# Second-half FFNs: one product of 512 columns for high weights against high and low input

**Profile.** One profiled execution on the slowest core, in us unless ns is written; L12 is line 12 of the kernel. 1 busy time (PEld: TensorE's weight loads), 2 busy tenths in 40 slices (PEclk: granted clock), 3 DMA queues, 4 the chain that ended last, 5 costly groups with the idle time before them and its releaser, 6 DMA issues.

```text
span 2507.3 us, 50416 instructions
## 1 busy us (share of the span) xinstructions
PE 2368.4 (94%) x18374; PEld 2294.9 (92%) x18374; DVE 1412.1 (56%) x1968; ACT 1178.1 (47%) x1764; POOL 557.9 (22%) x589
## 2 busy tenths in 40 slices
PE   7999999999999999989999999986999999988998
PEld 7999886799999999877899989986999999987998
DVE  6556753455545556744655555467654655464553
ACT  5445533344435436433454355456654445445552
POOL 4321000043213310000332133123432123111320
PEclk9999998899999999988999999998999999988999
DMA  5554222245545544221355445533455455532553
GB/s 208 178 186 154 99 95 90 95 156 186 177 159 172 197 142 144 92 77 68 128 181 183 165 141 194 192 122 113 156 196 197 147 195 191 195 124 69 196 197 109
DMA packets 99270, 380.31 MB, mean 152 GB/s; under 512 B 10911, under 2 KB 13087, under 8 KB 99144
## 3 DMA queue, kind: packets, MB, share of 16 engines
q1 hardware_dynamic: 99144, 378.63, 44.5%
HBM read 377.52 MB, written 3.16 MB: 152 GB/s over the span
## 4 chain that ended last, share of the span: by engine, by line
PE 64%; issue 27%; DVE 3%; POOL 2%; ACT 1%; POOLq 1%; DVEq 1%; DMA 0%; ACTq 0%; SPq 0%
PE bank L564 20%; PE bank L566 20%; PE bank L565 20%; PE bank L625 1%; PE bank L626 1%; PE bank L627 1%; POOL midlo L1964 1%; POOLq L1919 1%; ACT whi L962 0%; PE bank L582 0%; POOLq L1907 0%; DVE cv L1694 0%; DVE wlo L1356 0%; DVE xlo L1367 0%; POOL reclo L1959 0%
## 5 line engine op out<-in xcount | busy, mean ns | idle before, releaser
L1356 DVE TENSOR_TENSOR wlo<-raw,whi 128x1024 fp32r<-128x1024 f32 (+1 forms) x660 | 873.2, 1334 | 531.6 <-ACT whi L962 530.9
L564 PE MATMUL bank<-xhi,wlo 128*128 128x272 f32 (+1 forms) x3392 | 984.2, 290 | 4.4 <-DVE z L1710 3.9
L566 PE MATMUL bank<-xhi,whi 128*128 128x272 f32 (+1 forms) x3392 | 978.0, 288 | 0.0
L565 PE MATMUL bank<-xlo,whi 128*128 128x272 f32 (+1 forms) x3392 | 976.0, 288 | 0.0
L962 ACT ACTIVATE whi<-raw 128x1024 fp32r<-128x1024 f32 (+1 forms) x660 | 729.1, 1117 | 494.1 <-PE bank L566 466.1
L564 PEld LDWEIGHTS bank<-xhi,wlo 128*128 128x128 f32 x3392 | 649.8, 192 | 7.8 <-issue 5.8
L566 PEld LDWEIGHTS bank<-xhi,whi 128*128 128x128 f32 x3392 | 648.8, 191 | 0.0
L565 PEld LDWEIGHTS bank<-xlo,whi 128*128 128x128 f32 x3392 | 648.1, 191 | 0.0
L564 PE MATMUL bank<-hidhi,wlo 128*128 128x272 f32 (+1 forms) x1408 | 400.5, 284 | 0.0
L566 PE MATMUL bank<-hidhi,whi 128*128 128x272 f32 (+1 forms) x1408 | 399.5, 284 | 0.0
L565 PE MATMUL bank<-hidlo,whi 128*128 128x272 f32 (+1 forms) x1408 | 399.3, 284 | 0.0
(11 more groups left out here) (319 smaller groups left out, 2662.0 us busy)
## 6 DMA issues: line engine op xcount, KB each, us to landing
raw<-ffn_gu SPq DMA_DIRECT2D x352, 512.0 KB, 3.5
raw<-ffn_down SPq DMA_DIRECT2D x128, 704.0 KB, 4.1
raw<-mix SPq DMA_DIRECT2D x120, 512.0 KB, 3.5
raw<-rec SPq DMA_DIRECT2D x28, 512.0 KB, 3.7
raw<-kv SPq DMA_DIRECT2D x16, 512.0 KB, 4.0
raw<-att SPq DMA_DIRECT2D x16, 512.0 KB, 3.8
bias_rows<-rows SPq DMA_DIRECT2D x8, 256.0 KB, 4.3
bias<-bias_rows SPq DMA_DIRECT2D x1, 1536.0 KB, 8.0
```

Of the source, the lines that this page charges most:

```text
L564: pe.matmul(out, wlo[:, slot, w], xh(i), start=(i == 0), stop=False)
L565: pe.matmul(out, whi[:, slot, w], xl(i), start=False, stop=False)
L566: mm = pe.matmul(out, whi[:, slot, w], xh(i), start=False, stop=(i == last))
L1356: dve.tensor_tensor(wlo[:, k, 0:cols], raw[:, k, 0:cols], whi[:, k, 0:cols].bitcast(F32), ALU.subtract).then_inc(lo_made, 1)
```

**Starting point.**

| what | before |
|---|---|
| median time of 3 runs (lowest to highest) | 2515.24 us (2514.94 to 2517.25) |
| the profiled execution: time, span | 2509.26 us, 2507.3 us |
| TensorE busy, share of span | 2368.4 us, 94% |
| VectorE busy | 1412.1 us, 56% |
| ScalarE busy | 1178.1 us, 47% |
| GpSimd busy | 557.9 us, 22% |
| mean DMA rate | 152 GB/s |

**Task.**

```python
def swiglu_2(x, w_gate, w_up, w_down):
    return (jax.nn.silu(x @ w_gate) * (x @ w_up)) @ w_down

def macaron_ffn(x, pre_g, post_g, w_gate, w_up, w_down):
    h = swiglu_2(rms_norm_2(x, pre_g), w_gate, w_up, w_down)
    return x + MACARON_WEIGHT * rms_norm_2(h, post_g)
```

**Modification.** In the second half (`c > 0`), `xhi` and `xlo` become two halves of one array, as do `hidhi` and `hidlo`. `whi` meets both halves in one matmul of 2 x 256 columns: columns 0 to 255 of the bank gather whi x xhi and wlo x xhi, columns 256 to 511 whi x xlo. ScalarE copies the second half of the bank to `z` (down: to `y`), VectorE adds the first half to it, and for a pair of gate and up tiles VectorE then multiplies both by `rstd` in one instruction of 512 elements. The eighth down tile of each FFN stays as it was. The squares of `h` between stages get room of their own (`h_squares`). The first half keeps its three products.

```diff
+            def high_low(out, slot, w, both, first, last):
+                x_hi = both[:, 0, :]
+                if last:
+                    pe.matmul(out[:, 0:SEQ], wlo[:, slot, w], x_hi, start=False, stop=False)
+                mm = pe.matmul(out[:, 0:2 * SEQ], whi[:, slot, w], both, start=first, stop=last)
+                if not last:
+                    mm = pe.matmul(out[:, 0:SEQ], wlo[:, slot, w], x_hi, start=False, stop=False)
+                return mm
...
+            def low_copy(to, b, done):
+                act.wait_ge(tile_done, done)
+                act.activation(to, b[:, SEQ:2 * SEQ], ACT.Copy).then_inc(low_out, 1)
...
+                def quad(b, next_cols, begun=False, banks=(0, 1, 2, 3)):
+                    for p in range(2):
+                        i = b * 2 + p
+                        tile = b * RING + j + 2 * p
+                        split = not (begun and p == 0)
+                        low_copy(z[:, p, c:T], bank[banks[2 * p]], tile + 1)
+                        if split:
+                            split_hi(b + q + 1, 2 * p, next_cols, tile + 1)
+                        hid_high(i - 1, 1 - p)
+                        act.wait_ge(hid_lo_made, f * KF + i - 1)
+                        low_copy(z[:, 2 + p, c:T], bank[banks[2 * p + 1]], tile + 2)
+                        if split:
+                            split_hi(b + q + 1, 2 * p + 1, next_cols, tile + 2)
+                        silu(i, p)
...
-                            act.wait_ge(tile_done, done)
-                            branch_out(post, 2 * b + p, bank[4 + p], done, vcol("ffn_post", 8 * (f - 4) + 2 * b + p))
+                            m = 2 * b + p
+                            whole = m == KD - 1
+                            if whole:
+                                act.wait_ge(tile_done, done)
+                            else:
+                                low_copy(y[:, m, c:T], bank[4 + p], done)
+                                act.wait_ge(tile_read, done)
+                            branch_out(post, m, bank[4 + p] if whole else None, done, vcol("ffn_post", 8 * (f - 4) + m))
...
+                def halves_added(to, b, t):
+                    dve.wait_ge(low_out, (f - 4) * LOWS + t + 1)
+                    dve.tensor_tensor(z[:, to, c:T], bank[b][:, 0:SEQ], z[:, to, c:T], ALU.add).then_inc(tile_read, 1)
+
+                def scaled(p):
+                    dve.drain()
+                    dve.tensor_tensor(z[:, p::2, c:T], z[:, p::2, c:T],
+                                      rstd[:, c:T].unsqueeze(1).to_broadcast([P, 2, SEQ]), ALU.mult).then_inc(z_made, 1)
...
+                        elif not (last and p == 1):
+                            dve.wait_ge(low_out, m + (f - 4) * LOWS + 2 * KF + 1)
+                            dve.tensor_tensor(y[:, at_m, c:T], bank[4 + p][:, 0:SEQ].unsqueeze(1), y[:, at_m, c:T],
+                                              ALU.add).then_inc(tile_read, 1)
```

More of the change, by code:

```diff
@@ L49 @@
 FFN_TILES = 2 * KF + KD
+LOWS = FFN_TILES - 1
 def mixer_tiles():
@@ L265, in program @@
         h = at("h", [P, KD, T], F32)
-        xhi = at("xhi", [P, KD, T], F32R)
-        xlo = at("xlo", [P, KD, T], F32R)
+        x_both = at("x_both", [P, 2, KD, T], F32R)
+        xhi, xlo = x_both[:, 0, :, :], x_both[:, 1, :, :]
         consts = at("consts", [P, N_CONST], F32)
@@ L287, in program @@
         hbase = top[0]
-        hidhi = at("hidhi", [P, KF, T], F32R)
-        hidlo = at("hidlo", [P, KF, T], F32R)
+        hid_both = at("hid_both", [P, 2, KF, T], F32R)
+        hidhi, hidlo = hid_both[:, 0, :, :], hid_both[:, 1, :, :]
         ebase = top[0]
@@ L352, in program @@
         pt2 = at("pt2", [P, 2, 3 * P], F32, H)
-        assert H[0] <= ebase
+        squares_at = ebase - 4 * T * 4
+        assert H[0] <= squares_at
+        h_squares = at("h_squares", [P, 4, T], F32, [squares_at])
         bank = [ctx.enter_context(nc.psum_tensor(f"bank{i}", [P, 512], F32)) for i in range(8)]
@@ L393, in program @@
         silu_made = sem("silu_made")
+        z_made, low_out = sem("z_made"), sem("low_out")
         hid_made, hid_hi_made, hid_lo_made = sem("hid_made"), sem("hid_hi_made"), sem("hid_lo_made")
@@ L556, in _, with wide_product @@
         def _(pe):
+            def high_low(out, slot, w, both, first, last):
[6 more added lines that the diff above has]
+                return mm
+            def wide_product(out, parts, both, waits=None):
+                last = len(parts) - 1
+                for i, (slot, tile) in enumerate(parts):
+                    if waits:
+                        waits(i)
+                    mm = high_low(out, slot, slice(tile * P, tile * P + P), both(i), i == 0, i == last)
+                mm.then_inc(tile_done, 1)
             def split_product(out, parts, xh, xl, waits=None, signal_half=False):
@@ L615, in t_wide, with first_tiles @@
                 return t.shape[2] == T
-            def first_tiles(q, group, src, c, ready, norm=None):
+            def first_tiles(q, group, src, c, ready, norm=None, wide=False):
                 hi, lo = src
@@ L623, in products @@
                 def products(k, i):
+                    if wide:
+                        return high_low(bank[k], k, slice(i * P, i * P + P), x_both[:, :, i, c:T], i == 0, i == 7)
                     out, w = bank[k][:, 0:T - c], slice(i * P, i * P + P)
@@ L660, in ffn, with tile @@
             def ffn(q, j, x, n, f, c, main_norm=True):
-                group = 3 if c else 2
-                first_tiles(q, group, (xhi, xlo), c, inputs_ready(x))
+                wide, group = c > 0, 3 if c else 2
+                def tile(q, k, count, b):
+                    if not wide:
+                        return k8_tile(q, k, count, b, (xhi, xlo), c)
+                    pe.wait_ge(lo_made, q * RING + k + 1)
+                    if count is not None:
+                        pe.wait_ge(tile_read, count)
+                    wide_product(bank[b], [(k, i) for i in range(8)], lambda i: x_both[:, :, i, c:T])
+                first_tiles(q, group, (xhi, xlo), c, inputs_ready(x), wide=wide)
                 for t in range(group, 2 * RING):
-                    k8_tile(q + t // RING, t % RING, j + 4 if t == 7 else None, early_bank(t), (xhi, xlo), c)
+                    tile(q + t // RING, t % RING, j + 4 if t == 7 else None, early_bank(t))
                     if t == (4 if c else 3) and main_norm:
@@ L670, in ffn @@
                     for k in range(RING):
-                        k8_tile(b + q, k, b * RING + j + k - 3, k, (xhi, xlo), c)
+                        tile(b + q, k, b * RING + j + k - 3, k)
                 def down(b, last=False):
@@ L681, in waits @@
                                 pe.wait_ge(hid_lo_made, f * KF + i + 1)
-                        split_product(bank[4 + m][:, 0:T - c], [(2 * m + i // 11, i % 11) for i in range(KF)],
-                                      lambda i: hidhi[:, i, c:T], lambda i: hidlo[:, i, c:T], waits,
-                                      signal_half=last and m == 1)
+                        parts = [(2 * m + i // 11, i % 11) for i in range(KF)]
+                        if wide and not (last and m == 1):
+                            wide_product(bank[4 + m], parts, lambda i: hid_both[:, :, i, c:T], waits)
+                        else:
+                            split_product(bank[4 + m][:, 0:T - c], parts, lambda i: hidhi[:, i, c:T],
+                                          lambda i: hidlo[:, i, c:T], waits, signal_half=last and m == 1)
                 with pe.Fori(0, FFN_DOWN_QUADS - 1 if c else FFN_DOWN_QUADS) as b:
@@ L976, in branch_out @@
                 to = sqt[:, m % 2, c:T] if m else acc[:, c:T]
+                src = y[:, m, c:T] if b is None else b[:, 0:SEQ]
                 if m == 0:
@@ L980, in branch_out @@
                     act.wait_ge(sq_added, done // 8 * 6 + m - 2)
-                act.activation(to, b[:, 0:SEQ], ACT.Square, bias=square_bias).then_inc(y_sq, 1)
+                act.activation(to, src, ACT.Square, bias=square_bias).then_inc(y_sq, 1)
                 if bias is None:
-                    act.activation(y[:, m, c:T], b[:, 0:SEQ], ACT.Identity, scale=scale).then_inc(tile_read, 1)
+                    scaled = act.activation(y[:, m, c:T], src, ACT.Identity, scale=scale)
                 else:
-                    act.activation(y[:, m, c:T], b[:, 0:SEQ], ACT.Identity, scale=scale, bias=bias).then_inc(tile_read, 1)
+                    scaled = act.activation(y[:, m, c:T], src, ACT.Identity, scale=scale, bias=bias)
+                if b is not None:
+                    scaled.then_inc(tile_read, 1)
             def warm_sqrt():
@@ L1009, in first_splits, with ffn_wide, silu, hid_high @@
                     split_hi(q + 2, 1, CH8, j + 6)
+            def low_copy(to, b, done):
+                act.wait_ge(tile_done, done)
+                act.activation(to, b[:, SEQ:2 * SEQ], ACT.Copy).then_inc(low_out, 1)
```

(80 more changed lines are left out.)

**Forecast.** TensorE was taken to bound the four second-half FFNs. 2024 steps at 11 ns each gave 22 us off 2515, with copies and additions counted as nothing: 2493 us, range 2485 to 2508.

**Outcome.** New time over old: 0.9963, so close to no change.

| what | before | after |
|---|---|---|
| median, 12 runs each (lowest to highest) | 2512.11 us (2506.05 to 2517.25) | 2502.07 us (2498.20 to 2508.00) |
| ratio after to before, 95% interval | | 0.9963 (0.9952 to 0.9975) |
| span of the profiled execution | 2507.3 us | 2502.5 us |
| matmuls | 18374 | 16350 |
| VectorE, ScalarE, GpSimd busy | 1412.1, 1178.1, 557.9 us | 1479.5, 1241.4, 591.7 us |

The change makes the kernel 10.0 us faster, where 22 were forecast. The two profiled executions differ by only 4.8 us, because the second half's first FFN began at 1458.3 us of the span before and at 1462.8 us in the changed kernel. In another execution of the same changed kernel it began at 1457.1 us, so these 4.5 us are scatter of the first half and no cost of the change.

A forecast was written before the change was run, and what follows sets the result against it.

The forecast's parts named there:

- What bounds the kernel: Second-half FFNs: TensorE, busy without a gap at 2.4 GHz, sets the end; VectorE busy 56 and ScalarE 51 of 100 us.
- The number of steps: Four second-half FFNs: 4 x (44 x 8 + 8 x 22 - 22) = 2024 steps each lose one instruction and one weight load.
- The worth of a step: Each changed 128-row step in the second-half FFNs saves 11 ns, one matmul's nearly fixed cost; 22 us over 2024 steps.
- the slope between its two pitches: Down-product matmuls of 256 and 272 columns: their slope alone would leave 6.4 ns fixed, and 13 us gained.
- Copies and additions cost nothing: Per tile, a ScalarE copy and VectorE addition, some 0.4 us each, go to half-idle engines; nothing counted.
- The hand-over in the down stage: From a product's end to the last subtraction, 5.2 us becomes about 6.4, fitting within the next product's 7.5 us.
- A microsecond lost per FFN at the starts: At FFN starts, ScalarE's copies stand ahead of the splits; a microsecond per FFN may be lost, not counted.
- The way to slower: Second-half FFNs: no gain from merging plus a missed down hand-over adds 12 us, giving 2527 us; slower had chance 0.08.
- A cost wholly by column: Half of the slower case: the matmuls' 11.5 ns is a cost per column, so merging gains nothing.
- A hand-over that misses: Half of the slower case: the longer hand-over misses by 0.5 us in each of 24 down products, adding 12 us.

**Why the prediction was half right.**

The forecast was 2493 us, 22 us gained; measured were 10.0 us (2512.11 to 2502.07, ratio 0.9963, 0.9952 to 0.9975). The sign and the place were right, one term was twice too large.

**The main cause of the outcome.** In the four FFNs TensorE sets the pace, and in 2024 steps the change issues two matmuls where there were three. The product of 512 columns does not cost much less than the two of 256 that it replaces. In a kernel of matmuls alone, every other engine idle, an fp32r matmul of 256 columns took 118.1 ns and one of 512 took 231.7, where two of 256 take 236.2: 4.5 ns saved. In the mix of the real steps it was 5.8 ns (354.4 ns for three of 256, 348.6 for 512 and 256). By 2024 steps that is 9.1 to 11.7 us. In the kernel, TensorE's part of the change alone gained 8.6 us (2502.69 against 2511.32, ratio 0.9960, 0.9947 to 0.9973), and the full change, measured again on the same chip, 9.2 us.

**What bounds the kernel: right.** TensorE ran without a gap at 2.4 GHz before and after, over 100 us in the first of these FFNs, with other engines at 56 and 51 us before, 68 and 63 after.

**The number of steps: right.** 18374 matmuls became 16350, 2024 fewer.

**The worth of a step: wrong, and the step that failed.** The prediction took one matmul's time above its columns at 2.4 GHz at two widths, 256 and 272 (118.0 - 106.7 and 125.0 - 113.3 ns, "about 11.5 ns above their columns, nearly a fixed cost of one matmul"), and counted 11 ns a step, as if 512 columns carried no more than that. They carry 18.4 ns: 231.7 against 213.3. Two matmuls of 256 carry 22.8, so the merge saves 4.5 and not 11. The time above columns is 11.4, 11.7 and 11.8 ns at 256, 272 and 320 columns, 15.2 and 14.9 at 384 and 448, and 18.4 at 512. So the two widths of the kernel before could not show it; between them the cost is as good as fixed. The prediction also gave the slope between its two pitches, which "would leave only 6.4 ns fixed, and 13 us gained", but didn't put it into the sum. That reading is nearer, in part by luck: it rests on 7.0 ns for 16 columns, and by 256 and 320 columns the slope is (145.1 - 118.1) / 64 = 0.42 ns, which would leave some 10 ns fixed. In bfloat16, also measured alone, the time above columns is 2.4 to 2.6 ns at 256, 384 and 512 columns, so there it is fixed.

**Copies and additions cost nothing: right.** With all of them in place and the wide matmul issued as two of 256, the kernel took 2511.41 us against 2511.32, ratio 0.9998 (0.9987 to 1.0009). VectorE was busy 70 us longer and ScalarE 64 us in that run, all of it in idle time. GpSimd was busy 36 us longer as well, with the same 589 instructions; the prediction didn't count that, and it cost nothing either.

**The hand-over in the down stage: right.** From the end of a product to the last weight subtraction 6.3 us passed, 6.4 were forecast, under a product of 7.70 us. TensorE has no new wait.

**A microsecond lost per FFN at the starts: not in the way that was named.** The prediction saw it where ScalarE's copies stand ahead of the weight splits. TensorE's waits for low inputs are 11.1 us before and after. One FFN of the four did lose about a microsecond, by the granted clock: in the first 40 us of the second FFN its mean was 0.96 before and 0.93 after, and this FFN gained 0.94 us in gate and up where the others gained 1.9 to 2.2. With the merge alone it was 0.93 too, and 0.96 with the wide matmul issued as two of 256; why the clock differs stays open.

**The way to slower** had two halves. A cost wholly by column came nearer than the sum did: 512 columns carry 18.4 of the 22.8 ns that two of 256 do. A hand-over that misses did not come: 1.4 us were left in each down product (7.70 - 6.3 us).

**What to carry to other kernels.**

A matmul's time above its columns at the clock is not a fixed cost because two close widths agree on it. What a merge saves is two narrow matmuls less the wide one, so measure at the width that the merged matmul will have. Here a kernel of matmuls alone gave it: 236.2 less 231.7 ns. Where the trace has only close widths, neither the clock nor their slope tells it (22 and 13 us here, 10.0 measured), and the range should hold the case that little is saved. Engines that are idle a third of the time could take the copy and the addition of each tile here without moving the end, but a gain of about 5 ns a step needs thousands of merged steps to be seen.

**What the runs showed of the hardware.**

- fp32r matmuls with 128 by 128 weights and a weight load each took 118.1, 125.0, 145.1, 175.2, 201.6 and 231.8 ns for 256, 272, 320, 384, 448 and 512 columns; bfloat16 took 109.1, 162.5 and 215.9 ns for 256, 384 and 512. So fp32r is 8% slower at 256 columns and 7% at 512. The clock of these stretches was the full 2.4 GHz: 256 columns took the same 118 ns in the kernel at a granted clock of 1.00.
- Time above columns at 2.4 GHz grew for fp32r from 11.4 ns at 256 columns to 18.5 at 512, most of it between 320 and 384 and between 448 and 512. For bfloat16 it was 2.4 to 2.6 ns.
- Load of the other engines didn't show in it: a step of three matmuls took 354.4 ns alone and 7.79 / 22 us = 354 ns in the down stage, a merged one 348.6 ns alone and 7.70 / 22 us = 350 ns, with DMA, ScalarE and VectorE at work.
- Input of 512 columns in two runs of 256, 8.7 KB apart, was as fast as in one run (231.6 and 231.8 ns).
- GpSimd's own instructions grew longer when VectorE and ScalarE got more to do. With the same 589 instructions it was busy 557.9 us before and 556.0 with the merge alone, but 591.7 in the changed kernel and 593.5 with the copies and additions and no merge. Its subtraction for `hidlo` took 954 ns on the mean before, 882 with the merge alone and 1262 in the changed kernel (1500 to 1600 us of the span). Which of the two engines does it wasn't tried.
